# VectorE counts one of the four tiles in the second attention block's search, ScalarE the other three

### What does this kernel compute?

```
n_sel = min(TOPK_MAX, k.shape[1] // 4)                       # 256 of 1024 keys
rel_idx = relu(einsum('bqhd,bsd->bqhs', iq, ik))
score = einsum('bqh,bqhs->bqs', iw * IDX_SCALE, rel_idx)
score = where(visible(q_pos, k_pos), score, -inf)
top_val, top_idx = lax.top_k(score, n_sel)
```

### What does the change do?

In stage h four tiles are searched (`N_IDX` is 4), in stage m two (`N_IDX` is 2). `N_DVE` is the number of tiles that VectorE counts, the shortest first; it goes from 2 to 1 in stage h and stays 1 in stage m. All loops over `ON_DVE` and `ON_ACT` follow it, so tile 5 of 768 scores goes from VectorE's counts to ScalarE's, and into the two later recounts.

```diff
@@ -249,7 +249,7 @@
     for t in SEARCHED:
         off[t] = sum((n + 1) * P for n in SEARCHED if n < t)
     WORK = sum((t + 1) * P for t in SEARCHED)
-    N_DVE, N_SEARCH = N_IDX // 2, N_IDX
+    N_DVE, N_SEARCH = 1, N_IDX
     ON_DVE, ON_ACT = SEARCHED[:N_DVE], SEARCHED[N_DVE:]
     COLUMN = {t: n for n, t in enumerate(SEARCHED)}
     ROUNDS = 32
```

### Where does the old version spend its time?

One profiled execution on the slowest core, in us unless ns is written; L12 is line 12 of the kernel. 1 busy time (PEld: TensorE's weight loads), 2 busy tenths in 40 slices (PEclk: granted clock), 3 DMA queues, 4 the chain that ended last, 5 costly groups with the idle time before them and its releaser, 6 DMA issues. The chain is left out here.

```text
span 2792.9 us, 38259 instructions
## 1 busy us (share of the span) xinstructions
PE 2549.3 (91%) x14986; PEld 2251.0 (81%) x14986; DVE 1501.9 (54%) x3002; ACT 913.4 (33%) x1535; POOL 167.8 (6%) x259
## 2 busy tenths in 40 slices
PE   6999999998888899999798878888999989999999
PEld 5899999897677777798565866777778888999998
DVE  4444444543577655653443478877655434444444
ACT  3122222332345333432212366653334223222221
POOL 0000000232011000031000000100000000000000
PEclk9999999999999999999898899999999999999999
DMA  4332222443533333354432523322222241222221
GB/s 147 116 99 70 76 79 72 148 136 96 140 102 104 106 97 87 99 148 123 144 127 94 165 57 100 100 74 78 76 70 61 74 156 60 76 76 76 76 76 68
DMA packets 332210, 274.43 MB, mean 98 GB/s; under 512 B 30944, under 2 KB 300672, under 8 KB 331392
## 3 DMA queue, kind: packets, MB, share of 16 engines
q1 hardware_dynamic: 332032, 271.99, 32.6%
HBM read 226.89 MB, written 34.83 MB: 94 GB/s over the span
## 5 line engine op out<-in xcount | busy, mean ns | idle before, releaser
L1075 ACT ACTIVATE w_hi<-w_raw 128x2048 fp32r<-128x2048 f32 (+1 forms) x160 | 304.1, 1900 | 350.2 <-PE a_result L925 116.7
L1564 DVE TENSOR_TENSOR w_lo<-w_raw,w_hi 128x2048 fp32r<-128x2048 f32 (+1 forms) x160 | 364.7, 2279 | 34.9 <-ACT w_hi L1075 34.3
L871 PE MATMUL a_result<-w_hi,a_XTh 128*128 128x256 f32 (+1 forms) x400 | 114.9, 287 | 3.0 <-issue 1.5
L872 PE MATMUL a_result<-w_lo,a_XTh 128*128 128x256 f32 (+1 forms) x400 | 113.4, 283 | 0.0
L873 PE MATMUL a_result<-w_hi,a_XTl 128*128 128x256 f32 (+1 forms) x400 | 113.4, 283 | 0.0
L903 PE MATMUL a_gate<-a_XTh,w_hi 128*128 128x320 f32 x352 | 109.2, 310 | 0.0
L903 PE MATMUL a_up<-a_XTh,w_hi 128*128 128x320 f32 x352 | 109.1, 310 | 0.0
L903 PE MATMUL c_gate<-c_XTh,w_hi 128*128 128x320 f32 x352 | 108.8, 309 | 0.0
L905 PE MATMUL a_gate<-a_XTh,w_lo 128*128 128x320 f32 x352 | 108.8, 309 | 0.0
L905 PE MATMUL a_up<-a_XTh,w_lo 128*128 128x320 f32 x352 | 108.8, 309 | 0.0
L903 PE MATMUL c_up<-c_XTh,w_hi 128*128 128x320 f32 x352 | 108.8, 309 | 0.0
(11 more groups left out here) (450 smaller groups left out, 7337.8 us busy)
## 6 DMA issues: line engine op xcount, KB each, us to landing
w_raw<-in_w_gate SPq DMA_DIRECT2D x88, 512.0 KB, 4.0
w_raw<-in_w_up SPq DMA_DIRECT2D x88, 512.0 KB, 5.3
w_raw<-in_w_down SPq DMA_DIRECT2D x44, 1024.0 KB, 4.9
w_raw<-in_w_in SPq DMA_DIRECT2D x18, 1024.0 KB, 5.3
w_raw<-in_w_out SPq DMA_DIRECT2D x8, 1024.0 KB, 8.4
shared<-in_cache_diff_k SPq DMA_DIRECT2D x8, 1024.0 KB, 5.3
s_v_in<-in_cache_diff_v SPq DMA_DIRECT2D x8, 1024.0 KB, 5.3
h_keys<-key_scr SPq DMA_DIRECT2D x4, 1024.0 KB, 6.3
```

Of the source, the lines that this page charges most:

```text
L871: pe.matmul(out, XTh[:, i, tok], hi[:, i], start=(i == 0), stop=False)
L872: pe.matmul(out, XTh[:, i, tok], lo[:, i], start=False, stop=False)
L1075: act.activation(w_hi[:, slot(c), 0:n], w_raw[:, slot(c), 0:n], ACT.Copy).then_inc(hi_split, 1)
L1564: dve.tensor_tensor(w_lo[:, slot(c), 0:n], w_raw[:, slot(c), 0:n], w_hi.bitcast(F32)[:, slot(c), 0:n], ALU.subtract).then_inc(lo_split, 1)
```

### What were the times without the change?

| | |
|---|---|
| time, median of 3 runs | 2798.56 us (2798.29 to 2803.51) |
| profiled execution, its own time | 2794.69 us |
| its span | 2792.9 us |
| TensorE busy, share of the span | 91% |
| VectorE busy | 54% |
| ScalarE busy | 33% |
| mean granted clock of TensorE | 0.963 |

### Did it help?

The edit cost 0.54% of the run time.

The kernel became slower: 2817.87 us against 2803.51 us, medians of five runs each (2816.39 to 2818.14 and 2798.29 to 2806.24), ratio 1.0054 with a 95% interval of 1.0039 to 1.0069, or about 15 us. Of the later executions of before, one was slow (4214.44 us at a granted clock of 0.555); it counts neither in the medians nor in the ratios, and the ratios aren't simple quotients of the medians. Runs of one kernel differ by several us in stages that the change does not touch, and the profiled execution of before, at 2794.69 us, was one of the quicker ones: its stage h begins its search at 1607.0 us, that of after at 1614.5 us.

A forecast was written before the change was run, and what follows sets the result against it. The prediction took VectorE as the fullest engine in the search and TensorE as the bound of most of the kernel. It summed 2798.6 - 6 + 1.5 = 2794 us, between 2781 and 2808 us 8 times in 10.

The forecast's parts named there:

- Where the change acts: Stage h's search, 1607 to 1849 us, 32 rounds in about 242 us: only it and the recounts behind it can change.
- Costs of the single operations: Search: 768-score count about 1.05 us a round on VectorE (34 us), 1.15 us on ScalarE (37 us), 0.92 without read and gap.
- VectorE as the fullest engine, so that unloading it frees the stretch: Search, per 50 us: VectorE falls from 43.3 to about 36.3 busy, ScalarE rises from 34.4 to about 42.0; TensorE 41.2.
- a net gain of 6 us of the search: Stage h's search: of the 34 us taken off VectorE, about 6 us were expected to shorten it.
- ScalarE's 58.8 us of idle time in front of candidates: Stage h's search: ScalarE sits idle 58.8 us waiting for VectorE's candidates.
- The recounts, put at 1.5 us: Behind the search: two more counts of 1 us on VectorE, busy 39.1 of 50 us there, give back about 1.5 us.
- The way to end slower: Search: longer ScalarE round trip makes TensorE wait, 0.3 us in each of 32 rounds; with the recounts about 2810 us.

### Why was the prediction wrong?

The forecast was 2794 us, faster, with a range of 2781 to 2808 us; the kernel took 2817.87 us against 2803.51 us, 0.54% slower. "The search" is the stretch of the second attention block from the first candidate threshold to the last, through which its 32 rounds of counting run.

**The main cause, shown.** ScalarE's added count of 768 scores, 0.92 us and its accumulator read in each of 32 rounds, lengthens the block that VectorE and TensorE wait behind. Given to ScalarE alone, with VectorE's counts left as they were, it made the search 24.8 us longer (239.9 to 264.7 us). Taking the count off VectorE alone, with nothing given to ScalarE, made it 6.0 us shorter. Both together, which is the change, made it 16.6 us longer (256.5 us). ScalarE works through its list in order: its tanh, its rounding copy, its exponentials and its copies of the probabilities stand behind the counts. VectorE, done with its single count, stood waiting for the tanh and the rounding copy (49.8 us in the search after, 19.8 us before), and TensorE for the copies of the probabilities (26.4 against 15.3 us). The Trainium skill, "PSUM — Partial Sum Buffer", section "Engine vs sequencer instructions", says that ScalarE's and VectorE's queues are strict first in, first out; the timelines here agree, with a tanh that starts 0.03 us after the last read of a count and VectorE idle 3.32 us in front of its product.

**Where the change acts: right.** Only the search could move: from the last candidate to the last gate product the second attention block took 366.4 us before and 365.7 us after.

**Costs of the single operations: right.** 0.92 us was forecast for the count on ScalarE, and 0.92 us was its shortest. VectorE lost 30.7 us of busy time in the search and ScalarE gained 31.4 us, against 34 and 37 us in the forecast (the stretch ends at the last candidate, so it holds 31 of the 32 rounds, and an accumulator read overlaps the end of its count).

**VectorE as the fullest engine, so that unloading it frees the stretch: the step that failed.** Busy times of 43 us for VectorE, 41 for TensorE and 34 for ScalarE in a stretch of 50 us were read as room on ScalarE. But the two engines count side by side in each round, and ScalarE's block of counts was the longer one already: in all 32 rounds of before VectorE had its two counts done 1.97 to 2.22 us after the candidate, and ScalarE its two only after 2.44 to 3.84 us. The change took from the shorter block and added to the longer. The forecast saw exponentials and copies queue behind ScalarE's longer counts, and still booked a net gain of 6 us of the search. That happens to be what VectorE's relief alone is worth, 6.0 us; the cost on ScalarE's side, 24.8 us by itself and 22.6 us on top of the relief, had no term in the sum.

**ScalarE's 58.8 us of idle time in front of candidates: misread.** It stood in the forecast as a sign of room. It fell only to 44.2 us with the change, and to 51.0 us with 30 us of counts taken off VectorE and nothing given to ScalarE, so most of it didn't go with those counts. In one round with the change ScalarE sat idle 2.44 us for its candidate, and ahead of that candidate VectorE had itself waited 2.26 us for a weight rounded by ScalarE:

```profile
1706.90 2.29 DVE L1564 TENSOR_TENSOR w_lo<-w_raw,w_hi 128x2048 fp32r<-128x2048 f32 x1 [2.26 <-ACT w_hi L1075]
```

What the rest of the 44.2 us consists of was not worked out.

**The recounts, put at 1.5 us: nothing measurable**, by the same 366.4 and 365.7 us.

**The way to end slower was named with the right mechanism in part, and sized too small.** It had TensorE wait for exponentials and copies of probabilities behind longer counts, at 0.3 us a round and 2810 us in all. TensorE's wait for the copies did grow, by 11.1 us; VectorE's waits for the tanh and the rounding copy, which grew by 30.0 us, weren't in it. The search lost 16.6 us in 32 rounds, 0.52 us a round. The round trip through ScalarE as such, which it named as the source of these waits, was not it: with candidates formed from counts one round older, so that the wait for the last counts was gone, the search took 257.4 us, as long as with the change.

**What stays open.** With the same work on ScalarE but the added count put into the following step, the search took 246.5 and 247.2 us in two placings, against 256.5 and 257.3 us in two traces of the change. So about 10 of the 16.6 us come from heaping three counts into two steps of every three. Whether the other 7 us are the sheer sum of ScalarE's work or the one step in three that still holds 3.6 us of counts was not separated.

### What carries over to other kernels?

Before work is moved from a busy engine to an idler one, look in the timeline at one step in which both work in parallel and ask which of them ends it; the busy shares didn't say it here. In this kernel the cost of adding to the later one was the delay of what stands behind it in its list, and the gain of shortening the earlier one was mostly a longer wait. When the work has to go to the later engine, look for steps that carry none of it: here they won back about 10 of 16.6 us.

### What did the runs show that was not expected?

Taking 30 us of VectorE's work out, with nothing given to ScalarE, of a search in which VectorE was the fullest engine (84% busy) shortened it by 6 us only; VectorE's waits for ScalarE's tanh and rounded copy grew by 12.6 us at the same time (19.8 to 32.4 us).

TensorE's mean granted clock in the search fell from 0.94 to 0.91 with the change, and was 0.89 in the second trace of it; 1.0 is the level of 2.4 GHz, and the mean mixes it with stretches at 1.2 GHz. Its busy time was 198.1, 199.1 and 201.9 us, so of the loss at most 1 to 4 us can be slower matmuls; the rest is waiting. With the count taken off VectorE and nothing given to ScalarE the clock was 0.91 as well, in a search 6.0 us shorter than before's, so the lower clock doesn't account for the loss.
